# First pieces of the next layer's w_in requested and rounded under the last expert pair, last pair's gate and up behind two give-backs, transposes of h first

### Which function is being tuned?

```python
hn = rms_norm(h, attn_norm[l])
z = split_in(hn @ w_in[l])                      # w_in[l]: 1024 x 2644
...                                             # four token mixers on z, 4 heads of 64 each
merged = merged + gate * (o.reshape(B, S, MIX_WIDTH) @ w_branch[l, i])   # gate = sigmoid(hn @ w_gate[l, i])
h = h + merged @ w_out[l]
h = h + hier_moe(rms_norm(h, ffn_norm[l]), ...) # 64 experts, 2 per token, silu(x @ w_gate[e]) * (x @ w_up[e]) @ w_down[e]
...
return rms_norm(h, final_norm)                  # after the second layer
```

### What does the change do?

- The sync engine requests pieces 0 and 1 of the next layer's w_in when 31 of the 32 pairs are through gate and up, piece 3 after the 32nd, piece 2 after 31 downs, and the small loads (`load_small2`) last; before, the small loads came first and all four pieces after the last gate and up.
- The four places of a_hi change order, so that the first three lie where the last pair's gate and up were.
- ScalarE rounds pieces 0 and 1 between the last pair's `hidden_out` and `y_out`; VectorE makes their rests before and after its last `y_out`. This holds for layer 1's pieces; layer 0's are rounded in the layer.
- In both layers TensorE takes the last pair's gate and up behind the two give-backs of the quad before, and does the transpose and down of the pair before it right after.
- At the head of a layer the transposes of h come before those of the position rows ("pe") and the bias row ("bc"), and only these wait for the small rows. In the first layer piece 0 and the gain are requested ahead of the second tile of x. The squares of h move in between the roundings, and the row of the norm behind both rests.

```diff
@@ -161,7 +161,7 @@
...
 
-T_USE = (["pe"] + [("hn", t, g) for t in range(NT) for g in range(2)] + [("src", i) for i in range(5)]
+T_USE = ([("hn", t, g) for t in range(NT) for g in range(2)] + ["pe"] + [("src", i) for i in range(5)]
          + ["ckv"] + [("src", i) for i in range(5, 10)] + ["kc", "cmph"]
@@ -205,6 +205,15 @@
...
     f"e{k}{i}" for k in ("gu", "d") for i in range(NSLOT))
+
+
+def slot_of(b):
+    return b % NSLOT if b < E else (4, 1)[b % 2]
+
+
+def use_of(b):
+    i = slot_of(b)
+    return b // NSLOT + 1 if b < E else len(range(i, E, NSLOT)) + (b - E) // 2 + 1
 
@@ -260,7 +269,7 @@
...
         a_lo = [over(f"a_lo{i}", "ring", [P, 2048], skip=8192 * i) for i in range(NRAW)]
-        a_hi = [over(f"a_hi{i}", "ring", [P, 2048], skip=8192 * (NRAW + i)) for i in range(NHI)]
+        a_hi = [over(f"a_hi{i}", "ring", [P, 2048], skip=8192 * (NRAW + (0, 2, 3, 1)[i])) for i in range(NHI)]
         hn_hi = over("hn_hi", "ring", [P, KC, T], skip=8192 * (NRAW + NHI))
@@ -463,7 +472,7 @@
...
 
-        def load_rows(sp, l, names):
+        def load_rows(sp, l, names, sem=s_next_small):
 
@@ -476,8 +485,9 @@
...
                     "swa_sinks": lambda: (row[0:1, 76:80], src)}[name]()
-                sp.dma_start(dst, src).then_inc(s_next_small, 16)
-
+                sp.dma_start(dst, src).then_inc(sem, 16)
+
+        SMALL_AT = [16 * 7 + 16 * 8 * i for i in range(DEPTH)]
         ROWS = ("attn_norm", "nsa_pe_k", "nsa_pe_v", "ffn_norm", "moe_b_group", "moe_b_expert", "fox_forget_bias",
@@ -508,9 +518,9 @@
...
             sp.dma_start(cst[:, 0:N_FIRST], A["consts"][:, 0:N_FIRST]).then_inc(s_pre["c1"], 16)
+            load_rows(sp, 0, ROWS[0:1], s_pre["c1"])
+            load_piece(sp, 0, 0, s_next[0])
             sp.dma_start(h[:, 1, :], xt[:, 1, :]).then_inc(s_pre["x1"], 16)
-            load_rows(sp, 0, ROWS[0:1])
-            load_piece(sp, 0, 0, s_next[0])
             load_rows(sp, 0, ROWS[1:])
@@ -591,16 +601,16 @@
...
 
-                    i = b % NSLOT
+                    i, back = slot_of(b), NSLOT if b < E else 2
                     if part == "gu":
                         if b >= NSLOT:
-                            sp.wait_ge(S["gu"], (b - NSLOT) // 2 + 1)
+                            sp.wait_ge(S["gu"], (b - back) // 2 + 1)
                         for k, name in enumerate(("moe_w_gate", "moe_w_up")):
...
                         if b >= NSLOT:
-                            sp.wait_ge(S["down"], (b - NSLOT) // 2 + 1)
+                            sp.wait_ge(S["down"], (b - back) // 2 + 1)
                         src = A["moe_w_down"][bass.ds(l, 1), bass.ds(e, 1)].rearrange("l e (p k) n -> (l e p) (k n)", k=2)
@@ -623,6 +633,15 @@
...
                             load_expert(e, e, "d")
+                if l + 1 < DEPTH:
+                    sp.wait_ge(s_clear, l + 1)
+                    sp.wait_ge(S["gu"], E // 2 - 1)
+                    for i in range(2):
+                        load_piece(sp, i, l + 1, s_next[i])
+                    sp.wait_ge(S["gu"], E // 2)
+                    load_piece(sp, 3, l + 1, s_next[3])
+                    sp.wait_ge(S["down"], E // 2 - 1)
+                    load_piece(sp, 2, l + 1, s_next[2])
                 with overflow(sp):
@@ -631,16 +650,10 @@
...
                     sp.wait_ge(S["down"], (E + MORE) // 2)
+                    sp.wait_ge(S["share"], 2 * (NQUAD + MORE // 4))
                 if l + 1 < DEPTH:
-                    sp.wait_ge(s_clear, l + 1)
                     sp.wait_ge(S["share"], 2 * NQUAD)
-                    sp.wait_ge(S["down"], E // 2 - 2)
                     load_small2(sp, l + 1)
-                    sp.wait_ge(S["gu"], E // 2)
-                    load_piece(sp, 3, l + 1, s_next[3])
-                    sp.wait_ge(S["down"], E // 2 - 1)
-                    for i in range(3):
-                        load_piece(sp, i, l + 1, s_next[i])
 
@@ -686,15 +699,14 @@
...
 
-                pe.wait_ge(s_next_small, 128 * (l + 1))
-                transposes("pe", [pe_in[:, j, :] for j in range(2)] + [pe_in[0:KC, 2, :]])
                 for t in range(NT):
...
                         transposes(("hn", t, q), [h[:, t, k:D:KC] for k in range(4 * q, 4 * q + 4)])
-                    if not t:
-                        g = G_use(pe, "bc")
-                        pe.matmul(g[:, 0, 0:80], ones[0:1, :], row[0:1, :], start=True, stop=True).then_inc(S["g"], 1)
+                pe.wait_ge(s_next_small, SMALL_AT[l])
+                transposes("pe", [pe_in[:, j, :] for j in range(2)] + [pe_in[0:KC, 2, :]])
+                g = G_use(pe, "bc")
+                pe.matmul(g[:, 0, 0:80], ones[0:1, :], row[0:1, :], start=True, stop=True).then_inc(S["g"], 1)
 
@@ -1016,8 +1028,8 @@
...
                         b = 2 * n + x
-                        pe.wait_ge(S[f"egu{b % NSLOT}"], 32 * (b // NSLOT + 1))
-                        w.append(ew[b % NSLOT][:, 0:4096].rearrange("p (a k n) -> p a k n", a=2, k=KC))
+                        pe.wait_ge(S[f"egu{slot_of(b)}"], 32 * use_of(b))
+                        w.append(ew[slot_of(b)][:, 0:4096].rearrange("p (a k n) -> p a k n", a=2, k=KC))
                     for c in range(KC):
@@ -1048,8 +1060,8 @@
...
                         b = 2 * n + x
-                        pe.wait_ge(S[f"ed{b % NSLOT}"], 16 * (b // NSLOT + 1))
-                        w.append(ew[b % NSLOT][:, 4096:6144].rearrange("p (j n) -> p j n", j=2))
+                        pe.wait_ge(S[f"ed{slot_of(b)}"], 16 * use_of(b))
+                        w.append(ew[slot_of(b)][:, 4096:6144].rearrange("p (j n) -> p j n", j=2))
                     for f in range(2):
@@ -1078,13 +1090,19 @@
...
                     gate_up(2 * first)
-                    for n in range(2 * first, 2 * last):
-                        if n + 1 < 2 * last:
-                            gate_up(n + 1)
+                    for n in range(2 * first, 2 * last - 2):
+                        gate_up(n + 1)
                         turn_hidden(n)
...
                         down(n)
+                    turn_hidden(2 * last - 2)
+                    for t in range(NT):
+                        give_back(last - 2, t)
+                    gate_up(2 * last - 1)
+                    down(2 * last - 2)
+                    turn_hidden(2 * last - 1)
+                    down(2 * last - 1)
                     if last == NQUAD and l + 1 < DEPTH:
@@ -1120,7 +1138,7 @@
...
 
-                def round_piece(q):
+                def round_piece(q, l=l):
 
@@ -1148,18 +1166,17 @@
...
                 act.activation(spare, ones[:, 0:1], ACT.Sqrt)
-                T_out("pe", peT[:, :], CMP_LEN + KC)
-                round_piece(0)
+                if not l:
+                    round_piece(0)
                 for t in range(NT):
...
                                        hnT[:, 4 * q:4 * q + 4, t * P:(t + 1) * P], ACT.Copy).then_inc(S["nhi"], 1)
-                    if not t:
+                    if not l and not t:
                         round_piece(1)
-                for t in range(NT):
-                    h_ready(act, l, t)
                     act.activation(hn[:, t, :], h[:, t, :], ACT.Square, accum_out=ss[:, t:t + 1]).then_inc(S["ss"], 1)
+                T_out("pe", peT[:, :], CMP_LEN + KC)
                 for i, n in enumerate(WIN):
@@ -1318,7 +1335,7 @@
...
                     lo, q = 2 * CAP * (n % 2), n // 2
-                    if n == E // 2 - 1 and l + 1 < DEPTH:
+                    if n == E // 2 - 3 and l + 1 < DEPTH:
                         act.wait_ge(s_clear, l + 1)
@@ -1334,9 +1351,17 @@
...
                             inputs_of(n + 2)
-                        if n + 1 < 2 * last:
+                        if n + 2 == 2 * last:
+                            hidden_out(n)
                             tanh_gate(n + 1)
-                        hidden_out(n)
+                        elif n + 1 < 2 * last:
+                            tanh_gate(n + 1)
+                            hidden_out(n)
+                        else:
+                            hidden_out(n)
+                            if last == NQUAD and l + 1 < DEPTH:
+                                for i in range(2):
+                                    round_piece(i, l + 1)
                         y_out(n)
@@ -1391,7 +1416,10 @@
...
 
-                dve.wait_ge(s_next_small, 128 * (l + 1))
+                if l:
+                    dve.wait_ge(s_next_small, SMALL_AT[l])
+                else:
+                    dve.wait_ge(s_pre["c1"], 32)
 
@@ -1442,18 +1470,16 @@
...
                            hn_hi[:, 4 * q:4 * q + 4, t * P:(t + 1) * P].bitcast(F32), ALU.subtract).then_inc(S["nlo"], 1)
-                    if not t:
-                        rest_of_piece(0)
-                    else:
-                        dve.wait_ge(S["ss"], NT)
-                        TS(rms, ss, 1.0 / D, EPS, ALU.mult, ALU.add).then_inc(S["ms"], 1)
-                        rest_of_piece(1)
```

(29 more changed lines are left out.)

### Where does the old version spend its time?

One profiled execution on the slowest core, in us unless ns is written; L12 is line 12 of the kernel. 1 busy time (PEld: TensorE's weight loads), 2 busy tenths in 40 slices (PEclk: granted clock), 3 DMA queues, 4 the chain that ended last, 5 costly groups with the idle time before them and its releaser, 6 DMA issues.

```text
span 1595.9 us, 16614 instructions
## 1 busy us (share of the span) xinstructions
PE 1437.6 (90%) x6370; PEld 724.9 (45%) x6370; DVE 540.3 (34%) x1008; ACT 421.9 (26%) x822; POOL 7.4 (0%) x20
## 2 busy tenths in 40 slices
PE   6986999989998989889989869998999988988988
PEld 5964875742222222222278658757322222222222
DVE  4462675751111111111154546667311111111112
ACT  4552544221111111111145335432211111111111
POOL 0000000000000000000000000000000000000000
PEclk9999999989999999999989989998999999999999
DMA  6544324599999999999925342337999999999994
GB/s 205 189 157 159 106 106 158 203 388 421 420 421 421 418 421 420 421 420 420 371 94 195 106 159 106 122 144 295 390 421 421 420 421 421 421 420 420 421 421 190
DMA packets 107945, 488.82 MB, mean 306 GB/s; under 512 B 14593, under 2 KB 35153, under 8 KB 58706
## 3 DMA queue, kind: packets, MB, share of 16 engines
q1 hardware_dynamic: 107858, 487.65, 76.4%
HBM read 486.57 MB, written 1.05 MB: 306 GB/s over the span
## 4 chain that ended last, share of the span: by engine, by line
SPq 39%; PE 38%; DVE 10%; DMA 6%; ACT 4%; issue 2%; ACTq 0%; DVEq 0%
SPq L600 26%; SPq L605 13%; PE psA L1024 7%; PE psG L682 7%; PE psA L682 6%; DMA ew<-in_moe_w_up 5%; PE psG L883 4%; PE psT L1057 3%; PE psG L925 3%; DVE a_lo L1420 2%; PE psG L1070 2%; PE psO L864 1%; ACT hn L1239 1%; PE psT L652 1%; ACT a_hi L1133 1%
## 5 line engine op out<-in xcount | busy, mean ns | idle before, releaser
L1024 PE MATMUL psA<-ew,xe 128*32 128x512 f32 x2048 | 478.3, 626 | 66.6 <-DMA ew<-in_moe_w_up 59.1
L1024 PEld LDWEIGHTS psA<-ew,xe 128*32 128x32 f32 x2048 | 140.5, 114 | 401.9 <-issue 398.0
L1057 PE MATMUL psT<-ew,ptb 128*32 128x512 f32 x1024 | 232.1, 595 | 1.5 <-ACT ptb L1316 1.5
L1846 DVE SCALAR_TENSOR_TENSOR ptb<-ptb,psA 64x256 f32<-64x256 f32 x64 | 26.8, 419 | 477.9 <-ACT ptb L1310 477.9
L1420 DVE TENSOR_TENSOR a_lo<-ring,a_hi 128x2048 fp32r<-128x2048 f32 (+2 forms) x56 | 119.9, 2162 | 118.7 <-ACT a_hi L1133 118.6
L1858 DVE COPY ysb<-psT 64x512 f32<-64x512 f32 x64 | 44.1, 689 | 288.3 <-PE psT L1057 288.3
L1310 ACT ACTIVATE ptb<-psA 64x256 f32<-64x256 f32 x64 | 24.2, 378 | 433.8 <-PE psA L1024 433.8
L1057 PEld LDWEIGHTS psT<-ew,ptb 128*32 128x32 f32 x1024 | 54.0, 109 | 167.6 <-issue 165.5
L1070 PE MATMUL psG<-ysb,share 128*128 128x512 f32 x256 | 126.4, 617 | 1.8 <-DVE ysb L1858 1.8
L1326 ACT ACTIVATE ysb<-psT 64x512 f32<-64x512 f32 x64 | 37.8, 591 | 326.2 <-PE psT L1057 321.1
L1133 ACT ACTIVATE a_hi<-ring 128x2048 fp32r<-128x2048 f32 (+2 forms) x56 | 99.7, 1805 | 47.6 <-DMA ring<-in_w_gate 31.2
(11 more groups left out here) (280 smaller groups left out, 1288.5 us busy)
## 6 DMA issues: line engine op xcount, KB each, us to landing
ew<-in_moe_w_gate SPq DMA_DIRECT2D x128, 1024.0 KB, 26.3
ew<-in_moe_w_up SPq DMA_DIRECT2D x128, 1024.0 KB, 26.6
ew<-in_moe_w_down SPq DMA_DIRECT2D x128, 1024.0 KB, 26.7
ring<-in_w_gate SPq DMA_DIRECT2D x32, 1024.0 KB, 5.4
ring<-in_w_in SPq DMA_DIRECT2D x20, 884.0 KB, 4.8
ring<-in_w_branch SPq DMA_DIRECT2D x8, 1024.0 KB, 4.9
ring<-in_w_out SPq DMA_DIRECT2D x8, 1024.0 KB, 10.5
ring<-in_nsa_w_k SPq DMA_DIRECT2D x4, 1024.0 KB, 5.6
```

Of the source, the lines that this page charges most:

```text
L1024: m = pe.matmul(psA[lo:lo + CAP, :], xe[:, h, x, c, :], w[x][:, :, c, :], start=(c == 0), stop=(c == KC - 1))
L1057: m = pe.matmul(psY[lo:lo + CAP, f, :], hidT[:, h, j, CAP * x:CAP * (x + 1)], w[x][:, j, 512 * f:512 * f + 512], start=(j == 0), stop=(j = ...
```

### What were the times without the change?

| | before |
|---|---|
| median of three runs | 1595.9 us |
| profiled execution, its own time | 1597.78 us |
| its span in the trace | 1595.9 us |
| PE busy | 1437.6 us (90%) |
| DVE busy | 540.3 us (34%) |
| ACT busy | 421.9 us (26%) |
| mean over the span | 306 GB/s read and written |
| DMA in 718.50 to 748.50 us (experts) | 421 GB/s, share 1.01 |

### What was predicted before the run?

The prediction took the kernel as transfer-bound except at both layer heads and behind the last expert weights, where TensorE is the path; -4.5 - 3 + 2 = -5.5 us gave 1590.4 us, range 1585.5 to 1594.5 us.

### Did it help?

New time over old: 0.992, so faster.

The changed kernel takes 1584.35 us (median of four runs, 1581.98 to 1585.89) against 1597.0 us. Timed again beside later experiments it took 1584.81 us against 1597.51 us, ratio 0.9926 (0.9906 to 0.9946). By the medians it is 12.7 us faster both times; the prediction had 1590.4 us and 1585.5 to 1594.5 us as the range.

A forecast was written before the change was run, and what follows sets the result against it.

The forecast's parts named there:

- The first head: Start of layer 0: TensorE's 3.60 us wait inside hn @ w_in goes, plus perhaps half of 3 us slow-clock cost: -4.5 us.
- All later work hangs on the head and shifts with it.: Behind the heads, including the experts' 421 GB/s stretch: all work moves with the head's time, so no further change.
- The second head: Start of layer 1: 3.08 us wait and 1.3 us slow-clock cost go, first matmul starts about 1 us later: -3 us.
- The last pairs: End of each layer: give-backs moved ahead wait for a copy, last down has none covering its hidden copy: +1 us each.
- The give-backs put in front fill no gap.: Before the last pair's gate and up: its weights were waited for only 0.30 us, so give-backs there save nothing.
- The rival: Late pieces 0 and 1 delay ScalarE's last copy some 3 us, clock falls at new starts: about 1598 us; no own chance.
- the terms of the tails: Ends of both layers, last expert pairs reordered: +1 us in each layer, +2 us in all.

### Why was the prediction wrong?

The measured gain of 12.7 us (13.4 us between the two profiled executions) has three sources: the head of the second layer with 5.8 us, the last pairs of both layers with 3.9, the head of the first layer with 3.7. The forecast of 5.5 us missed the first of them by half and had the wrong sign for the second. What it lacked there is that the new order puts two matmul groups on different output rows side by side, and TensorE overlaps them, which is worth 1.8 us in each layer. "Old tail" and "new tail" are the two orders of TensorE's last two pairs (30 and 31 of each layer), from gate and up of pair 30 to the last give-back; "new head" is the new order at the start of a layer. Of the eight kernels profiled, six have the new head and two the old one (the kernel before, and the same with the new tail alone).

- *The first head: the wait of 3.60 us goes and half of 3 us of slow clock, -4.5 us.* Measured -4.58 us at the end of hn @ w_in, but the two terms named make 5.1, so the hit is in part luck. The wait gave its 3.60 us and the start came 0.19 us earlier; the matmuls themselves took 0.8 us less, not 1.5. A slow stretch is still there, now at the start of hn @ w_in (1.84 us for four matmuls, 0.97 at full pace), where before it came behind the wait. Over the six profiles with the new head the end comes at 76.9 us on average, against 81.0 and 79.1 in the two with the old one, so nearer -3 us.

- *"All later work hangs on the head and shifts with it."* This failed in part: at the first gate and up of the first layer's experts only 3.7 us are left. The first gate unit behind the head, 24 matmuls, took 5.82 us before and takes 7.39 after. Timeline and clock of it in the changed kernel:

```profile
85.07 1.20 PE L695 MATMUL psA<-a_hi,hn_hi 128*128 128x512 f32 x4 [3.10 <-ACT gt L1135]
...
87.50 1.91 PE L695 MATMUL psA<-a_lo,hn_hi 128*128 128x512 f32 x4
```

```profile
85.07:92.46 7.39, 7.39 (x26) 5.87 (x27) 0.00 (x0) 0.00 (x0) 0.00 (x0) 0.77 0.24 66
```

It begins behind a wait of 3.10 us at full pace (four matmuls in 1.20 us) and falls to 1.91 us for four; before, it waited 3.09 us and kept 1.09. The mean clock is 0.77 against 1.00. All six profiles with the new head show the slow pace, neither of the two with the old one. About 161 us behind the head four of the six, the changed kernel's profile among them, also wait 2.0 us for ScalarE's rows "hn" (changed kernel, then kernel before), where all others wait under 0.6:

```profile
237.44 1.09 PE L849 MATMUL psT<-cst,hn 128*128 128x128 f32 x8 [2.00 <-ACT hn L1256]
...
241.21 1.09 PE L837 MATMUL psT<-cst,hn 128*128 128x128 f32 x8 [0.55 <-ACT hn L1239]
```

The average at the first gate and up of layer 0 is 337.7 us against 338.3: most of the first head's gain is not kept there. The profiled execution of the changed kernel, at 335.68, is the best of the six. Why the clock falls in that unit was not tested.

- *The second head: no wait of 3.08 us and no slow clock behind it (1.3), but a start 1 us later, -3 us.* The terms named make 3.4. Wait and clock were seen rightly: from its start to its end hn @ w_in took 4.3 us less. The start behind the first transposes came 0.5 us later, 5.1 against 4.6, not 1 us. From the last give-back to the end of hn @ w_in the stretch fell by 5.84 us, of which 2.1 are idle time ahead of the first transposes, 3.35 to 1.24 us: a term that the sum put at nothing. In the two kernels with the old order of the head this idle time is 3.35 and 3.14 us, in the six with the new order 0.96 to 1.72. The forecast kept it, as nothing in the change seemed to touch it. With the new order of the head and the early requests, but neither the early rounding nor the new tail, the stretch is 72.80 us against 75.52; with the pieces rounded early too, 70.38. So the order brings about 3 us and the early rounding about 2.4, from one profile each; the changed kernel's own two profiles differ by 1.8 us here (69.68 and 67.87).

- *The last pairs: the give-backs fill no gap and only add waits, +1 us in each layer.* This is the step that failed by most: they brought 3.9 us (2.64 + 1.30). The two waits named, 0.51 us for the copy and 0.48 for the hidden rows, are there. What the forecast lacked is the neighbourhood of two matmul groups on different rows of the output: gate and up of pair 31 (7.06 us) and down of pair 30 (3.63 us) together took 8.82. With one give-back moved between them and the same work the overlap vanished, and the tail grew by 2.0 us in both layers, 0.2 of it for taking the give-backs apart. It then took 35.29 us where the old tail at the same pace took 34.62, so without the overlap the term would have been about +0.7, near the forecast.

- *"The give-backs put in front fill no gap."* It was read from one execution, in which pair 31 waited 0.30 us for its weights. It was so short because pair 30 had run at a clock of 0.81, 8.76 us in place of 7.06. Pair 31's weights landed 14.9 us behind the start of pair 30 whichever pace that one had. In three of the six old tails (three kernels, both layers) pair 30 ran fast, pair 31 waited 2.0 us and then ran slowly itself: 36.3 us against 34.6. In the new order pair 31 comes 17.4 us or more behind pair 30: the give-backs fill that wait, and a fast pair 30 is kept: 31.6 us, or 33.3 with a slow one. In layer 0 of the profiled pair of kernels this made 1.7 of the 2.64 us, less 0.4 us that the last copy waited for the roundings. That share is luck of the pair of executions: in its second profile the changed kernel met the slow pace in layer 0 and the fast one in layer 1. The six old tails have a mean of 35.4 us, the eight new ones 32.3.

- *The rival: pieces 0 and 1 land late, and the roundings hold back ScalarE's last copy by 3 us.* They did not land late: the second rounding waited 0.64 us for its piece, and the last give-back of layer 0 waited 1.28 us in place of 0.94.

On the sum: the terms of the tails were off by 5.9 us, that of the second head by 2.8; the 0.8 us more that the first layer kept back counted the other way. Timed alone, the tail's order gave 0.9976 and all the rest 0.9969 of the time before, together 0.9945; the whole gave 0.9915 and 0.9926. So the whole is 3 to 5 us better than its parts. The two paces can account for some of it: a new tail is 1.3 us shorter than an old one when pair 30 runs slowly and 4.7 when it runs fast, in each layer, and with the old tail pair 30 ran slowly in both layers behind the old head, but fast in three of four behind the new one. How much of the gap is such interplay and how much the spread between timings was not settled.

### What carries over to other kernels?

Before moving work, look at which rows of the output the matmuls on either side of it write: here two groups on different halves ran side by side as neighbours, and a full-width matmul between them cost the overlap, 1.8 us each time. A short wait ahead of a group says "no gap" only if the group before it ran at full clock (0.30 us behind a slow pair, 2.0 us behind a fast one); compare its duration with its sisters'. And when a wait at the head of a stage is removed, read the clock of the next stages too, since part of the gain can come back there.

### What did the runs show of the hardware?

- Matmul groups of 32 output rows each, on rows 64 to 127 and then on rows 0 to 63, overlapped by 1.9 us at their seam: 8.82 us for 7.06 + 3.63. The second group's first matmuls start at 1560.91 and 1561.37 us, while matmuls of the first group, which stand ahead of them in the program, start at 1561.33 and later. The Trainium skill, page "TensorE: Matmul & The Clock Gate", Part 3 (packing small matmuls), says that matmuls on different tile positions run concurrently in one array. The traces agree, here across two separate stages of the kernel.
- A wait of 2.0 us for weights could be followed by a stretch at a mean clock of 0.80 (8.76 us for 7.06), a mix of both clock levels, 1.2 and 2.4 GHz, and could also be followed by one at full clock: in the kernel with the new head but neither the early rounding nor the new tail, pair 29 of layer 1 waited 2.01 us and took 7.06 us, pair 30 waited 2.07 us and took 8.76. The Trainium skill, page "TensorE: Matmul & The Clock Gate", section "HAM oscillation", has waits for transfers throttle the clock anew; the traces agree for some of the waits only.
- The idle time of TensorE between the last give-back and layer 1's first transposes was 3.1 to 3.4 us with the "pe" transposes first, with nothing named as what ended it, and 1 to 1.7 us with those of h first; in three of these six the end of VectorE's sum into h is named. The rows that the "pe" transposes read had been requested some 280 us earlier in the kernel before (at 518 to 521 us). In each trace an instruction transfer of 0.02 MB starts 2.4 to 4.0 us before TensorE resumes (between 790.50 and 790.75 for a start at 793.58 after, between 795.50 and 795.75 for 798.24 with the tail alone). That this fetch is what it waits for was not tested.
